# An attention kernel's query norm: the reciprocal root as a power on GpSimd, fed by a VectorE copy with the constant added

## The chip, the cores and the metric

The kernel runs on all eight cores of one Trainium2 chip, one sample of the batch per core, with no traffic between the cores. The metric is device time in microseconds, that of the slowest core; the profile shows one execution on that core, core 3.

The engines go by these names: PE is TensorE (matrix products, out into PSUM), DVE is VectorE, ACT is ScalarE, POOL is GpSimd, SP is SyncE. Each works through its own list of instructions in order and waits on semaphores that the others raise.

## What is computed

A two-layer diffusion backbone over 2048 latent tokens and 256 context tokens, 1024 wide. In each layer a combined projection feeds attention, a short convolution, a Fourier mixer and a pooling mixer; their gated sum is projected and added, and a gated feed-forward network with a convolution follows. The change lies in the norm of the query heads:

```python
def rmsnorm(x, g):
    y = xf * lax.rsqrt(jnp.mean(xf * xf, axis=-1, keepdims=True) + NORM_EPS)
    return (y * g).astype(x.dtype)

q = rmsnorm(z[..., OFF_Q:OFF_K].reshape(b, n, N_HEADS, HEAD_DIM), q_gain)
if rope is not None:
    q = apply_rope(q, cos, sin)     # q * cos + rotated(q) * sin
```

Each head has 64 columns. Scores are q times k over 8, softmax runs over all latent and context keys, and the product with v is divided by the sum of the exponentials. In layer 0 the context tokens go through the same mixers, without rotation.

## The kernel before, in words

Activations lie transposed: channels on the 128 partitions, tokens along the free axis, in tiles of 512 tokens (four latent ones, numbered 1 to 4) and one of 256 (the context, number 0). A query unit `h = ("q", l, j, ti)` is a pair of heads (128 channels) for one tile of layer `l`, so there are 16 units for the latent tokens of each layer, and in layer 0 four more, 256 wide, for the context.

The attention stage of a layer walks over chunks, one per query unit: `chunks_of` lists them, `pairs_of` the steps (`ci`, `ki`), 18 key tiles of 128 per latent chunk. In a step PE makes the scores of the two heads two steps ahead (`scores`, four PSUM banks), ACT takes their exponential in one instruction of 128x1024 (L1246), and PE multiplies it with the values. `beside` squeezes the query unit of the **next** chunk into the same steps (`next_head`):

- steps 0 to 7: one matmul each of the projection (`q_proj`);
- DVE copies it out (`q_copy`, L1488) and scales it to `y` (L1490); POOL squares the copy (`q_square`, L1713);
- step 10: PE rotates `y` (`q_rot`, bank 6), and averages the squares over each head with a matrix of ones (`q_ss`, bank 7: the mean square, `hss`);
- after the exponential of step 11, ACT turns the mean square into its reciprocal root, as the logarithm of mean square plus constant (L1120) and the exponential of minus half of that (L1123); both are in `rstd`, called by `q_rstd`, and go to the buffer `hr`;
- DVE multiplies `y` with the cosines (L1502) and its rotation with the sines (L1504), POOL adds the two (`rotate`, L1686), and DVE multiplies the sum with `hr` (L1507). That is the query unit. The scores of the next chunk's first step, which PE issues in step 16, wait for it.

In chunks 12 to 14 of layer 0 a second unit of width 256 for the context tokens is projected in steps 13 to 16 (`side_head`); its mean square is made in step 3 of the chunk after, its root after step 4 there, and its multiplication (L1511) stands on DVE behind the division of the chunk before (`quotient`, L1523 to L1534) and ahead of the copy of the next unit. The first unit of each layer, `("q", l, 0, 1)`, is made ahead of the loop, while nothing else runs. In chunks 0 to 11 of layer 0, `beside` also runs the matmuls of layer 1's modulation in steps 12 to 17 (`mod_steps`), whose weights POOL loads; DVE copies them out behind the query unit (`mod_block`).

The order on every engine is written out by hand; buffers (`rs` with two slots for `hr` and the divisors, `tf`, `tb`) are given out by `plan` in the order of the program.

Of the kernel before, what the change touches and what calls it, by code (L numbers as in the profile page):

```python
# [7 lines left out]
F32 = mybir.dt.float32  # L8
BF16 = mybir.dt.bfloat16
AF = mybir.ActivationFunctionType  # L10
ALU = mybir.AluOpType
# [8 lines left out]
EPS = 1e-6  # L20
# [185 lines left out]
class Book:  # L206
# [10 lines left out]
    def up(self, sem, *names, frees=(), step=1):  # L217
        n = self.level.get(sem.name, 0) + step
        self.level[sem.name] = n
        for k in names:  # L220
            self.stands[k] = (sem.name, n)
        for k in frees:
            self.ends.setdefault(k, []).append((sem.name, n))
        return sem, step

    def at(self, *name):
        return [self.first.stands[name]] if self.first else []

    def free(self, *names):
        return [x for k in names if k is not None for x in self.first.ends[k]] if self.first else []  # L230
# [46 lines left out]
CW = [256, 512, 512, 512, 512]  # L277
# [29 lines left out]
def chunks_of(l):  # L307

    out = []
    for seg in segs_of(l)[::-1]:  # L310
        kts = [0, 1] if seg == "ctx" else list(range(2, 18)) + [0, 1]
        for ti in tiles_of(seg):
            for j in range(4):
                out.append((ti, j, kts))
    return out
# [6 lines left out]
def next_head(l, ci):  # L322

    if ci < 15:
        return ("q", l, (ci + 1) % 4, 1 + (ci + 1) // 4)
    return ("q", l, 3, 0) if ci == 15 and l < DEPTH - 1 else None


def side_head(l, ci):

    return ("q", l, ci - 12, 0) if l < DEPTH - 1 and 12 <= ci < 15 else None
# [171 lines left out]
def build_once(first):  # L503
    nc = bass.Bass("TRN2", target_bir_lowering=False)
    book = Book(first)
    at, free, up = book.at, book.free, book.up
# [21 lines left out]
    with contextlib.ExitStack() as es:  # L528
        def sb(name, shape, dt):
            return es.enter_context(nc.sbuf_tensor(name, list(shape), dt))  # L530
# [20 lines left out]
        tb = sb("tb", [128, 2, 512], BF16)  # L551
        mreg = sb("mreg", [128, 6, 512], BF16)
        epsc = sb("epsc", [128, 1], F32)
        ps = es.enter_context(nc.psum_tensor("ps", [128, 8, 512], F32))
        banks = [ps[:, i, :] for i in range(8)]

# [2 lines left out]
        def signal(name):  # L559
# [11 lines left out]
        vec_done, norm_done, head_done, conv_done, quot_done, mul_done, res_done = (  # L571
            signal(n) for n in ("vec_done", "norm_done", "head_done", "conv_done", "quot_done", "mul_done", "res_done"))

        rot_done, sum_done = (signal(n) for n in ("rot_done", "sum_done"))
# [11 lines left out]
        ringp, tfp, rsp, tbp, mhp, wdp, rop, wbp, wop, sqp, krp = plan()  # L586
# [9 lines left out]

        def rs_at(name, W=512):
            return rs[:, rsp.slot[name], 0:W]

# [7 lines left out]
        def bank(*name):  # L607
            return banks[book.bank_of(*name)]
# [6 lines left out]
        def cols(ti):  # L615
            return slice(C0[ti], C0[ti] + CW[ti])
# [487 lines left out]
        def scalar_program(e):  # L1104
# [13 lines left out]
            def rstd(out, bk, W, pname, rname, prior):  # L1118
                act.wait_ge(at(*pname), at("eps"), prior)
                e.activation(out=out, in_=bk[:, 0:W], func=AF.Ln, bias=epsc[:, 0:1]).then_inc(  # L1120
                    *up(rstd_done, ("ln", rname), frees=[pname]))
                act.wait_ge(at("ln", rname))
                e.activation(out=out, in_=out, func=AF.Exp, scale=-0.5).then_inc(*up(rstd_done, rname))  # L1123
# [51 lines left out]
            for l in range(DEPTH):  # L1175
# [47 lines left out]
                for seg in segs_of(l):  # L1223
# [6 lines left out]
                    for ch in range(2):  # L1230
                        for ti in tiles_of(seg):
                            evac(pbuf[:, ch, cols(ti)], bank("pq", l, ch, ti)[:, 0:CW[ti]], ("pq", l, ch, ti), ("po", l, ch, ti),
                                 scale=small("pscale", l * 2 + ch))
                def q_rstd(h):
                    W = CW[h[3]]
                    rstd(rs_at(("hr", h), W), bank("hss", h), W, ("hss", h), ("hr", h), free(*rsp.prior[("hr", h)]))

                q_rstd(("q", l, 0, 1))
                chunks_l = chunks_of(l)
                for pi, (ci, ki) in enumerate(pairs_of(l)):  # L1240
                    ti, j, kts = chunks_l[ci]
                    W = CW[ti]
                    n = ("p", l, pi)
                    b0 = 2 * (pi % 2)
                    act.wait_ge(at("s", l, pi), free(*mhp.prior[n]))
                    e.activation(out=mh2_at(n)[:, :, 0:W], in_=ps[:, b0:b0 + 2, 0:W], func=AF.Exp, scale=0.125).then_inc(  # L1246
                        *up(exp_done, n, frees=[("s", l, pi, 0), ("s", l, pi, 1)]))
                    if ci and ki == 4 and side_head(l, ci - 1):
                        q_rstd(side_head(l, ci - 1))
                    if ki == 11 and next_head(l, ci):  # L1250
                        q_rstd(next_head(l, ci))

                def gate(c, ti, i):
                    n = ("gt", l, c, ti, i)
# [70 lines left out]
        def vector_program(e):  # L1325
            dve = Queue(e, sems)
# [77 lines left out]
                                           dst[:, c0:c0 + n - 1], ALU.mult, ALU.add).then_inc(*up(conv_done, name))  # L1404

            e.memset(epsc[:, :], EPS).then_inc(*up(vec_done, ("eps",)))
            e.memset(VA[:, :, 64:128], 1.0).then_inc(*up(vec_done, ("ones", 0)))
            def add_down(l, g, ti, dch):
                r = resid(ti, dch)
# [17 lines left out]
            for l in range(DEPTH):  # L1427
# [65 lines left out]
                def q_turn(h):  # L1493
                    _, _, j, ti = h
                    W = CW[ti]
                    y, hr = tb_at(("y", h), W), rs_at(("hr", h), W)
                    dst = big[:, j, cols(ti)]
                    dve.wait_ge(at("y", h))
                    if ti > 0:
                        t1, t2 = tf_at(("t1", h), W), tf_at(("t2", h), W)  # L1500
                        dve.wait_ge(at("rope", l, ti), free(*tfp.prior[("t1", h)]))
                        e.tensor_tensor(t1, y, ropeq[:, 0, :], ALU.mult).then_inc(*up(head_done, ("t1", h), frees=[("y", h)]))  # L1502
                        dve.wait_ge(at("hrot", h), free(*tfp.prior[("t2", h)]))
                        e.tensor_tensor(t2, bank("hrot", h)[:, 0:W], ropeq[:, 1, :], ALU.mult).then_inc(  # L1504
                            *up(head_done, ("t2", h), frees=[("hrot", h)] + ([("rope", l, ti)] if j == 3 else [])))
                        dve.wait_ge(at("t12", h), at("hr", h))
                        e.tensor_tensor(dst, t1, hr, ALU.mult).then_inc(  # L1507
                            *up(head_done, ("qT", l, j, ti), frees=[("t1", h), ("hr", h)]))
                    else:
                        dve.wait_ge(at("hr", h))  # L1510
                        e.tensor_tensor(dst, y, hr, ALU.mult).then_inc(  # L1511
                            *up(head_done, ("qT", l, j, ti), frees=[("y", h), ("hr", h)]))
# [154 lines left out]
        def gpsimd_program(e):  # L1667
            pool = Queue(e, sems)
# [6 lines left out]
            def load_mod(l, blk):  # L1675
                load(("wmod", l, blk), wmod_d[l, blk].rearrange("p k c -> p (k c)"))
# [4 lines left out]
            def rotate(h):  # L1681
                W = CW[h[3]]
                if h[3] > 0:
                    t1 = tf_at(("t1", h), W)
                    pool.wait_ge(at("t1", h), at("t2", h))
                    e.tensor_tensor(t1, t1, tf_at(("t2", h), W), ALU.add).then_inc(*up(rot_done, ("t12", h), frees=[("t2", h)]))  # L1686
# [13 lines left out]
            for l in range(DEPTH):  # L1700
# [8 lines left out]
                def q_square(h):  # L1709
                    W = CW[h[3]]  # L1710
                    qc = tf_at(("qc", h), W)
                    pool.wait_ge(at("qc", h), free(*tbp.prior[("hsq", h)]))
                    e.tensor_tensor(tb_at(("hsq", h), W), qc, qc, ALU.mult).then_inc(*up(sum_done, ("hsq", h), frees=[("qc", h)]))  # L1713

                for blk in mods_in(l, 0):
                    load_mod(l + 1, blk)
                def load_br(c):
                    n = ("wbr", l, c)
                    pool.wait_ge(free(*wbp.prior[n]))
                    if c == 0:  # L1720
                        pool.wait_ge(at("pb", l, 1, 16))
                    if c == 1:
                        pool.wait_ge(free(("rope", l, 4)))
                    e.dma_start(out=wbr_at(l, c), in_=wbr_d[l, c].rearrange("p k c -> p (k c)")).then_inc(
                        *up(wbr_in[wbp.slot[n]], n, step=16))
# [23 lines left out]
                                *up(sum_done, n, frees=[("t2", l, c, ti, i), ("acc", l, c, ti)]))  # L1749

                q_square(("q", l, 0, 1))
                rotate(("q", l, 0, 1))
                for ci in range(len(chunks_of(l))):
                    if next_head(l, ci):
                        q_square(next_head(l, ci))
                        rotate(next_head(l, ci))
                    if side_head(l, ci):
                        q_square(side_head(l, ci))
                    if ci == 0:
                        load_br(0)  # L1760
                    for blk in mods_in(l, ci + 1):
                        load_mod(l + 1, blk)
# [154 lines left out]
```

## Time and profile before

| what | value |
|---|---|
| median of three runs | 2985.15 us (2976.70 to 2986.77) |
| span of the profiled execution, core 3 | 2978.3 us |
| spans of the eight cores | 2966.2 to 2978.3 us |
| PE busy | 2702.6 us, 91% |
| DVE busy | 1832.0 us, 62% |
| ACT busy | 1467.3 us, 49% |
| POOL busy | 469.5 us, 16% |
| attention loops | about 300 to 642 us (layer 0), 1780 to 2095 us (layer 1) |

The page gives the share of busy time of each engine over the whole span; the windows give it for a stretch. The timeline lists instructions with their start, their length, and in brackets the idle time of that engine just ahead of them and who ended it. An engine's idle time counts only where the chain that sets the end runs through it.

### The profile page before, as it was taken

How to read it: one execution, taken by the hardware profiler on the slowest of the kernel's cores; microseconds unless marked ns; L12 is line 12 of the kernel's file. 1: busy time of each engine (PE TensorE's matmuls, PEld its weight loads, DVE VectorE, ACT ScalarE, POOL GpSimd, SP SyncE). 2: the span in 40 equal slices, each digit the busy share in tenths (PEclk: the TensorE clock that was granted, in tenths of full speed). 3: DMA queues.
4: the chain of work that ended last, by engine and by line, in shares of the span. 5: the costliest groups of instructions: out<-in, count | busy, mean ns of one | idle time of the engine just before them, and what ended most of it. 6: DMA issues, size and time to landing. Idle time of an engine off the chain costs nothing.

```text
span 2978.3 us, 44258 instructions; the slowest of 8 cores (2966.2 to 2978.3 us)
## 1 busy us (share of the span) xinstructions
PE 2702.6 (91%) x14156; PEld 1225.3 (41%) x14156; DVE 1832.0 (62%) x2473; ACT 1467.3 (49%) x2128; POOL 469.5 (16%) x507
## 2 busy tenths in 40 slices
PE   4669899989999989999986789999999999999996
PEld 3336233225455445554543352222444433444443
DVE  0513455555446679888897234555445568888897
ACT  5614899952222653332227349999322265333235
POOL 0100111123443310000000001111343330000000
PEclk8779999989999999999998899999999999999998
DMA  9451233021121031220210310000221203122202
GB/s 215 90 126 33 51 54 53 15 40 29 35 45 27 9 62 31 42 37 15 36 30 15 87 19 9 4 4 15 45 45 26 45 16 59 20 43 43 43 15 114
DMA packets 44158, 129.86 MB, mean 44 GB/s; under 512 B 4384, under 2 KB 5536, under 8 KB 43936
## 3 DMA queue, kind: packets, MB, share of 16 engines
q0 software_dynamic: 31264, 94.52, 18.5%
q1 hardware_dynamic: 12672, 32.50, 3.4%
q8 instruction: 124, 2.03, 0.3%
q14 instruction: 98, 0.80, 0.1%
HBM read 213.12 MB, written 8.39 MB: 74 GB/s over the span
## 4 chain that ended last, share of the span: by engine, by line
PE 81%; ACT 6%; DMA 5%; DVE 4%; issue 3%; POOL 0%; DVEq 0%; ACTq 0%; SPq 0%; POOLq 0%
PE ps L732 80%; DMA big<-x 2%; ACT mreg L1246 2%; DMA mreg<-dftl 2%; DVE tf L1523 1%; DMA ring<-wmod 1%; ACT hT L1137 1%; ACT hT L1116 1%; ACT hT L1263 1%; PE ps L820 0%; ACT mreg L1116 0%; ACT L1120 0%; PE ps L1090 0%; DVE KTt L1637 0%; DMA out<-hT 0%
## 5 line engine op out<-in xcount | busy, mean ns | idle before, releaser
L732 PE MATMUL ps<-hT,ring 128*128 128x512 bf16 (+1 forms) x6416 | 1447.4, 371 | 23.9 <-ACT hT L1263 7.8
L732 PEld LDWEIGHTS ps<-hT,ring 128*128 128x128 bf16 x6416 | 630.1, 99 | 720.8 <-issue 57.9
L1246 ACT ACTIVATE mreg<-ps 128x1024 bf16<-128x1024 f32 (+1 forms) x584 | 561.6, 1025 | 56.9 <-PE ps L732 47.3
L1256 ACT ACTIVATE tb<-ps 128x512 bf16<-128x512 f32 (+1 forms) x288 | 164.4, 573 | 484.5 <-PE ps L732 472.3
L1149 ACT ACTIVATE pbuf<-ps 128x512 bf16<-128x512 f32 (+1 forms) x396 | 218.5, 570 | 356.4 <-PE ps L732 272.2
L732 PE MATMUL ps<-mreg,VA 128*128 128x512 bf16 (+1 forms) x1168 | 359.2, 385 | 32.6 <-DVE tf L1523 32.3
L1412 DVE SCALAR_TENSOR_TENSOR latT<-ps,vecs,latT 128x512 f32<-128x512 f32 x384 | 281.5, 746 | 83.3 <-PE ps L732 82.9
L1569 DVE TENSOR_TENSOR tf<-ps,tb 128x512 f32<-128x512 f32 (+1 forms) x216 | 142.8, 661 | 281.3 <-ACT tb L1256 115.3
L732 PE MATMUL ps<-big,KTt 64*128 64x512 bf16 (+1 forms) x1168 | 228.9, 387 | 35.6 <-ACT mreg L1246 27.6
L732 PE MATMUL ps<-big,mreg 128*128 128x512 bf16 (+1 forms) x864 | 228.2, 373 | 23.6 <-DVE big L1643 23.1
L1742 POOL TENSOR_TENSOR rs<-rs,tf 128x512 f32<-128x512 f32 (+1 forms) x144 | 173.5, 1205 | 385.7 <-DVE tf L1569 384.9
L1286 ACT ACTIVATE big<-big 128x1280 bf16<-128x1280 bf16 (+1 forms) x88 | 97.8, 1112 | 262.3 <-DVE big L1637 262.1
L732 PE MATMUL ps<-big,VA 128*128 128x512 bf16 (+1 forms) x720 | 197.0, 366 | 0.2 <-DVE big L1643 0.2
L1560 DVE SCALAR_TENSOR_TENSOR latT<-ps,vecs,latT 128x512 f32<-128x512 f32 x256 | 171.8, 742 | 0.2 <-PE ps L732 0.2
L732 PEld LDWEIGHTS ps<-big,KTt 64*128 64x128 bf16 x1168 | 59.4, 93 | 250.2 <-issue 248.9
L732 PE MATMUL ps<-big,cbt 128*128 128x512 bf16 (+1 forms) x608 | 160.5, 368 | 0.0
L732 PEld LDWEIGHTS ps<-mreg,VA 128*128 128x128 bf16 x1168 | 69.1, 97 | 176.1 <-issue 175.6
L732 PEld LDWEIGHTS ps<-big,mreg 128*128 128x128 bf16 x864 | 85.0, 99 | 119.1 <-issue 28.9
L1149 ACT ACTIVATE big<-ps 128x512 bf16<-128x512 f32 (+3 forms) x145 | 72.0, 536 | 116.0 <-PE ps L732 78.0
L1632 DVE SCALAR_TENSOR_TENSOR big<-pbuf,smalls_sb,big 128x1281 bf16<-128x1281 bf16 (+1 forms) x88 | 118.8, 1350 | 7.7
L1632 DVE SCALAR_TENSOR_TENSOR KTt<-pbuf,smalls_sb,KTt 128x1281 bf16<-128x1281 bf16 (+1 forms) x88 | 118.6, 1348 | 4.6
L1637 DVE SCALAR_TENSOR_TENSOR KTt<-pbuf,smalls_sb,KTt 128x1281 bf16<-128x1281 bf16 (+1 forms) x88 | 118.8, 1350 | 3.7
(119 smaller groups left out, 2544.5 us busy)
## 6 DMA issues: line engine op xcount, KB each, us to landing
ring<-wmod POOLq DMA_DIRECT2D x48, 512.0 KB, 5.4
ring<-win POOLq DMA_DIRECT2D x48, 512.0 KB, 7.2
ring<-wup POOLq DMA_DIRECT2D x44, 512.0 KB, 5.3
big<-x SPq DMA_DIRECT2D x4, 2048.0 KB, 21.0
mreg<-dftl SPq DMA_DIRECT2D x32, 256.0 KB, 3.0
out<-hT SPq DMA_DIRECT2D x4, 2048.0 KB, 7.6
mreg<-wdn POOLq DMA_DIRECT2D x24, 256.0 KB, 6.8
cbt<-wbr POOLq DMA_DIRECT2D x16, 320.0 KB, 8.3
```

The lines of the kernel that those rows point to most:

```text
L732: ins = e.matmul(out, a, b, start=start and i == 0, stop=stop and i == n - 1)
L1116: e.activation(out=sq_at(n, W), in_=resid(ti, k), func=AF.Square).then_inc(*up(sq_done, n))
L1149: e.activation(out=out, in_=in_, func=AF.Identity, **kw).then_inc(*up(evac_done, name, frees=[pname]))
L1246: e.activation(out=mh2_at(n)[:, :, 0:W], in_=ps[:, b0:b0 + 2, 0:W], func=AF.Exp, scale=0.125).then_inc(*up(exp_done, n, frees=[("s", l, pi ...
L1256: e.activation(out=tb_at(n, CW[ti]), in_=bank("g", l, c, ti, i)[:, 0:CW[ti]], func=AF.Sigmoid).then_inc(*up(gate_done, n, frees=[("g", l, ...
L1286: e.activation(out=hid(j)[:, c], in_=hid(j)[:, c], func=AF.Silu).then_inc(*up(silu_done, ("sl", l, j, p)))
L1412: e.scalar_tensor_tensor(r, bank("dp", l, g, ti, dch)[:, 0:CW[ti]], vecs[:, l, 0 if ti else 1, 5, dch:dch + 1], r, ALU.mult, ALU.add).then ...
L1560: e.scalar_tensor_tensor(r, bank("ob", l, c, ti, dch)[:, 0:CW[ti]], vecs[:, l, s, 2, dch:dch + 1], r, ALU.mult, ALU.add).then_inc(*up(res_ ...
L1569: e.tensor_tensor(out, bank("bo", l, c, ti, i)[:, 0:W], tb_at(("gt", l, c, ti, i), W), ALU.mult).then_inc(*up(mul_done, ("gb", l, c, ti, i ...
L1632: e.scalar_tensor_tensor(dst[:, a1:b], u[:, a1 - 1:b - 1], smalls[:, o:o + 1], dst[:, a1:b], ALU.mult, ALU.add).then_inc(*up(conv_done, (" ...
L1637: e.scalar_tensor_tensor(dst[:, z0:b - 1], u[:, z0 + 1:b], smalls[:, o + 2:o + 3], dst[:, z0:b - 1], ALU.mult, ALU.add).then_inc(*up(conv_ ...
L1742: e.tensor_tensor(acc, acc, t2, ALU.add).then_inc(*up(sum_done, ("ga", l, c, ti, i), frees=[("t2", l, c, ti, i)]))
```

## The change

ACT's `q_rstd` goes. DVE adds the constant to the mean square and copies it from PSUM to `hr`, at the head of `q_turn`, ahead of the products with cosines and sines. POOL raises `hr` to the power minus one half in place, as an operation of two tensors whose second is one column, broadcast. The power stands in POOL's order right behind the squaring of the same unit and ahead of `rotate`; for a context unit it stands at the head of the following chunk. The norm of keys and of the residual stream keeps ACT's two instructions.

```diff
+        mhalf = sb("mhalf", [128, 1], F32)
 # ACT
-                def q_rstd(h):
-                    W = CW[h[3]]
-                    rstd(rs_at(("hr", h), W), bank("hss", h), W, ("hss", h), ("hr", h), free(*rsp.prior[("hr", h)]))
-
-                q_rstd(("q", l, 0, 1))
...
-                    if ci and ki == 4 and side_head(l, ci - 1):
-                        q_rstd(side_head(l, ci - 1))
-                    if ki == 11 and next_head(l, ci):
-                        q_rstd(next_head(l, ci))
 # DVE
+            e.memset(mhalf[:, :], -0.5).then_inc(*up(vec_done, ("mhalf",)))
...
                     dst = big[:, j, cols(ti)]
+                    dve.wait_ge(at("hss", h), free(*rsp.prior[("hr", h)]))
+                    e.tensor_scalar(hr, bank("hss", h)[:, 0:W], EPS, None, ALU.add).then_inc(*up(head_done, ("ms", h), frees=[("hss", h)]))
                     dve.wait_ge(at("y", h))
 # POOL
+                def q_rstd(h):
+                    W = CW[h[3]]
+                    hr = rs_at(("hr", h), W)
+                    pool.wait_ge(at("ms", h), at("mhalf"))
+                    e.tensor_tensor(hr, hr, mhalf[:, 0:1].to_broadcast([128, W]), ALU.pow).then_inc(*up(sum_done, ("hr", h)))
...
                 q_square(("q", l, 0, 1))
+                q_rstd(("q", l, 0, 1))
                 rotate(("q", l, 0, 1))
                 for ci in range(len(chunks_of(l))):
+                    if ci and side_head(l, ci - 1):
+                        q_rstd(side_head(l, ci - 1))
                     if next_head(l, ci):
                         q_square(next_head(l, ci))
+                        q_rstd(next_head(l, ci))
                         rotate(next_head(l, ci))
```

## Rows read from the trace of the kernel before

**Rows 1.** The page, part 1: busy time, share, instructions of engines.

```profile
PE 2702.6 (91%) x14156; PEld 1225.3 (41%) x14156; DVE 1832.0 (62%) x2473; ACT 1467.3 (49%) x2128; POOL 469.5 (16%) x507
```

**Rows 2.** Windows of the attention loops of layer 0 and layer 1.

```profile
core 3: us, PE busy (x) PEld busy (x) DVE busy (x) ACT busy (x) POOL busy (x), PEclk, DMA share, GB/s
319.00:560.00 241.00, 223.36 (x1362) 77.08 (x1360) 138.11 (x193) 223.85 (x241) 40.12 (x46) 1.00 0.31 54
...
1796.00:2095.00 299.00, 274.07 (x1236) 73.59 (x1234) 156.28 (x175) 278.90 (x303) 36.77 (x30) 1.00 0.04 8
```

**Rows 3.** Timeline of one chunk of layer 0: start us, us, engine, line, operation.

```profile
356.40 0.68 DVE L1504 TENSOR_TENSOR tf<-ps,cbt 128x512 f32<-128x512 f32 x1
356.50 0.69 ACT L1120 ACTIVATE rs<-ps,epsc 128x512 f32<-128x512 f32 x1
...
357.23 1.26 POOL L1686 TENSOR_TENSOR tf<-tf 128x512 f32<-128x512 f32 x1 [1.89 <-DVE tf L1504]
...
358.66 0.69 DVE L1507 TENSOR_TENSOR big<-tf,rs 128x512 bf16<-128x512 f32 x1 [1.58 <-POOL tf L1686]
358.97 0.39 PE L732 MATMUL ps<-big,KTt 64*128 64x512 bf16 x2 [0.77 <-ACT mreg L1246]
...
362.85 0.39 PE L732 MATMUL ps<-big,KTt 64*128 64x512 bf16 x2
...
364.92 1.29 DVE L1523 COPY tf<-ps 128x512 f32<-128x512 f32 x2 [0.58 <-PE ps L732]
```

**Rows 4.** Timeline of one chunk of layer 1.

```profile
1872.42 0.69 ACT L1120 ACTIVATE rs<-ps,epsc 128x512 f32<-128x512 f32 x1
...
1874.88 0.39 PE L732 MATMUL ps<-big,KTt 64*128 64x512 bf16 x2 [0.90 <-ACT mreg L1246]
...
1878.68 0.39 PE L732 MATMUL ps<-big,KTt 64*128 64x512 bf16 x2
```

**Rows 5.** Timeline of the first query unit of layer 0, ahead of the loop.

```profile
297.86 0.69 ACT L1120 ACTIVATE rs<-ps,epsc 128x512 f32<-128x512 f32 x1 [3.03 <-PE ps L732]
...
300.12 0.69 DVE L1507 TENSOR_TENSOR big<-tf,rs 128x512 bf16<-128x512 f32 x1 [1.58 <-POOL tf L1686]
300.96 1.13 PE L732 MATMUL ps<-big,KTt 64*128 64x512 bf16 x4 [3.19 <-DVE big L1507]
```

**Rows 6.** Groups by line and form: busy us, mean ns, idle ahead.

```profile
L1530 DVE RECIPROCAL rs<-rs 128x512 f32<-128x512 f32 x32 | 107.3, 3352 | 3.3
...
L1686 POOL TENSOR_TENSOR tf<-tf 128x512 f32<-128x512 f32 x40 | 50.7, 1267 | 152.0 <-DVE tf L1383 98.8 <-DVE tf L1504 53.1
...
L1120 ACT ACTIVATE rs<-ps,epsc 128x512 f32<-128x512 f32 x48 | 33.2, 692 | 8.8 <-PE ps L732 8.7
...
L1123 ACT ACTIVATE rs<-rs 128x512 f32<-128x512 f32 x48 | 30.3, 631 | 4.4
...
L1488 DVE COPY tf<-ps 128x512 f32<-128x512 f32 x32 | 22.1, 692 | 76.0 <-PE ps L732 76.0
...
L1488 DVE COPY tf<-ps 128x256 f32<-128x256 f32 x4 | 1.7, 424 | 13.6 <-PE ps L732 13.6
```

**Rows 7.** Granted clock (column PEclk) in windows after gaps of PE.

```profile
301.00:305.00 4.00, 3.70 (x12) 0.89 (x12) 0.00 (x0) 2.90 (x3) 0.00 (x0) 0.50 0.00 0
305.00:309.00 4.00, 4.00 (x12) 0.76 (x10) 0.00 (x0) 2.05 (x2) 0.00 (x0) 0.53 0.00 0
...
630.00:636.00 6.00, 1.70 (x8) 0.55 (x8) 5.70 (x8) 0.57 (x1) 0.00 (x0) 0.50 0.00 0
```

**Rows 8.** Timeline: one gap of PE at the end of layer 0's attention.

```profile
634.30 0.70 PE L732 MATMUL ps<-mreg,VA 128*128 128x256 bf16 x2 [5.29 <-DVE tf L1523]
```

**Rows 9.** Timeline of DVE in chunk 13 of layer 0: context unit, then next copy.

```profile
573.54 0.42 DVE L1511 TENSOR_TENSOR big<-tb,rs 128x256 bf16<-128x256 bf16 x1
...
575.23 0.69 DVE L1488 COPY tf<-ps 128x512 f32<-128x512 f32 x1 [1.26 <-PE ps L732]
```

## The prediction

> **What bounds the kernel now.** I read the page's busy shares first: PE is busy 91% of the span, ACT 49%, POOL 16% [rows 1]. These are averages over stages, so the next view is the windows of the two attention loops, the only places where the removed instructions ran inside a loop. There PE and ACT are both near full: 223.4 and 223.9 us of 241 in layer 0, 274.1 and 278.9 of 299 in layer 1; POOL is busy 40 and 37 us, DVE about half [rows 2]. So neither PE nor ACT alone is the bound; they take turns inside a chunk, and the timeline of a chunk has to say where one waits for the other.
>
> It does. After the mean square of the next query unit is there, ACT runs the logarithm (start 356.50, 0.69 us) and the exponential (0.63 us on average) between two exponentials of scores, and PE, which needs those, stands idle for 0.77 us in layer 0 and 0.90 us in layer 1 [rows 3, 4, 6]. That stall is what the change can remove. The same timeline shows the other thing that matters: when the query unit is ready and when it is wanted. In the chunk of rows 3 the last product starts at 358.66 and ends at 359.35; the scores of the next chunk's first step, the first use of it, start at 362.85. So the unit is ready 3.5 us early. This is the slack that the new route may use up.
>
> **The change, part by part.**
>
> *Removed from ACT.* A full-width unit frees 0.69 + 0.63 = 1.32 us of ACT [rows 6]. What of it lies on the path is PE's stall. Chunks 0 to 11 of layer 0 have the modulation's matmuls in those steps and stall 0.77 us, the 18 others that prepare a latent unit (3 in layer 0, 15 in layer 1) 0.90 us [rows 3, 4], a pattern that repeats. 12 x 0.77 + 18 x 0.90 = 25 us at most. Behind this stall PE itself is late next, since it is about as full as ACT [rows 2], so the gain has a floor of nothing and a ceiling of 25 us.
>
> *Added to DVE.* 36 steps, 32 of 128x512 and 4 of 128x256, each a read of PSUM in f32 and a write to SBUF in f32. The nearest row is the copy of the same shape, 692 ns, and 424 ns at width 256 [rows 6]. DVE is not near full [rows 2]. But the step stands ahead of the cosine and sine products, and those now wait for the mean square; that costs nothing as long as the power takes longer than these two products, and otherwise under 1 us out of the 3.5 us of slack.
>
> *Added to POOL: the power.* No row of this trace shows it. Its low end is the plain operation of the same shape on the same engine, 1.27 us [rows 6]; below that it can't fall, as it reads and writes the same 512 elements per partition. For the other side, the nearest row of a harder function without a table is DVE's reciprocal: 3352 ns against 692 for a copy of that shape, 4.84 times [rows 6]. At that ratio one hard function on POOL would be 1.267 x 4.84 = 6.1 us. A power is a logarithm, a product and an exponential, so two hard functions; if they share one read and write, 1.27 + 2 x 4.87 = 11.0 us. A far end is two polynomials of eight steps, each step at the price of a plain operation: 16 x 1.27 = 20.3 us. All of these are estimates from those rows. I take the middle of one and two hard functions, **8.5 us**, because POOL's plain operation already takes 1.8 times DVE's product of that shape (1.26 against 0.69 us) [rows 3], so that its time is in part transport that a longer calculation would share; 1.27 and 20.3 stay as the ends.
>
> A rule of the Trainium skill speaks against this move: in "ScalarE: Activation LUTs", section "Rules for kernel authors", functions such as exp and sqrt are for ScalarE, as the only option. This trace agrees as far as it goes, since ACT does logarithm and exponential at 692 and 631 ns, no dearer than a copy [rows 6]; it has no function of that kind on POOL. By the rule the step stays on ACT and the time stays as it was.
>
> *The new chain.* It starts where ACT's logarithm started, when the mean square is there. Copy 0.69, handing over from DVE to POOL 0.15 (L1504 ends at 357.08, L1686 starts at 357.23), power P, then `rotate`, which now stands behind the power, 1.27, handing back 0.17 (358.49 to 358.66), product 0.69, on to PE 0.15 (300.81 to 300.96) [rows 3, 5, 6]. That is 3.12 + P. From 356.50 it ends at 359.62 + P against a need at 362.85; in layer 1 from 1872.42 at 1875.54 + P against 1878.68 [rows 3, 4]. So the power is hidden up to 3.2 us, fully with the gain up to about 2.3, and each further microsecond is paid in every chunk: PE stands at the first scores of the next chunk with everything else of that chunk behind it in its queue, and ACT has no scores to work on. On DVE the last product waits, and behind it the modulation copies and the division of the finished chunk; on POOL `rotate` and the weight loads of the next chunk wait, whose data is not needed before step 12 there, so that they cost nothing.
>
> There are 15 such hand-overs from chunk to chunk in each layer, 30 in all. The unit made in layer 0's chunk 15 is for the context and is not needed at once.
>
> *The sum at P = 8.5.*
> - 30 hand-overs x (8.5 - 3.2) = 159 us. The gain of the first part is inside this: with the chain as the bound, ACT's freed time is worth nothing.
> - PE now stands still some 6 us per chunk (5.3, and the 0.8 it reaches the place earlier). In this trace the granted clock was at half, 1.2 instead of 2.4 GHz, in the window around a gap of 5.3 us [rows 7, 8], and after a gap of 3.2 us it was 0.50 and 0.53 for the 8 us that followed [rows 5, 7], which loses 3.9 us of PE's work. The projection of the next unit runs right after the gap, so a good part lands on the chain; between 0 and 3.9 I take 2 us: 30 x 2 = 60 us.
> - The first unit of each layer has nothing beside it. Before, 300.96 - 297.86 = 3.10 us from mean square to scores [rows 5]; now 3.12 + P, so all of P is added: 2 x 8.5 = 17 us.
> - Three context units: DVE reaches them at 573.54, then copy 0.42, hand-overs 0.32, power at half width 4.25, product 0.42, so 578.95, where the next copy used to start at 575.23 [rows 6, 9]. 3 x 3.7 = 11 us.
>
> Together +247 us. On the profiled execution that is 2978.3 + 247 = 3225 us of span; the median of the runs lies 6.9 us above that span, so **3232 us**.
>
> **The rivals.**
>
> *The power is about as quick as a plain operation.* POOL has the room: it is busy 16% [rows 1]. With P from 1.3 to 2.3 us the chain ends before the scores want it, ACT's 1.32 us are gone and PE's stall with them: -25 us, +4 for the two first units, together -21: 2964 us. Speaking for it: it is one instruction over one full tensor. Against it: no function of this kind on this engine has a row, and the one hard function that has one off ACT takes 4.8 times a copy [rows 6]. The Trainium skill's "GPSIMD Engine Reference", section 4.1, has operations of one input at roughly line rate there, and the power's second operand is a single column; by that this rival holds, and only a run can tell. It decides from P = 2.9 us downward, where the gain still covers the first units and the context units.
>
> *The stall goes but PE is late at once, or the power just fits.* With P near 3 us, or with PE as full as the windows have it [rows 2], the freed ACT time finds nobody waiting: 2985 us within 9.
>
> *The power is far dearer.* At the far end of 20.3 us: 30 x 17.1 = 513, clock 60, first units 41, context units 3 x 9.6 = 29, together +643: 3628 us. For it: the engine's price for one plain step [rows 6]; against it: steps of one function need not each read and write memory.
>
> *The change keeps the clock up.* If the half-clock stretches don't come, or their loss falls where PE waits anyway, the forecast loses its 60 us: 3172 us. It is part of the forecast's own range.
>
> **How the numbers follow.** The forecast (P from 3.5 to some 20 us, slower) gets 0.74, the far dearer power beyond 3630 us 0.04, the quick power 0.14, no change 0.08. About 0.3%, 9 us, is what a measurement can tell from no change. Faster 0.14, same 0.08, slower 0.78. The sum is steep in P, some 30 us per microsecond, and P is the number that I don't have; so the range goes from the quick power to the far end, 2960 to 3625. The forecast's own range is 3000 to 3625.
>
> **What would show it right or wrong.** In the profile after: a new POOL group of 32 instructions of full width at the power's line with mean P, which decides everything, over 3.2 us for a slower kernel; DVE's last product (L1507 before) waiting for POOL for P + 1.4 us instead of 1.58; a new idle time of PE ahead of the scores, some 30 times, put down to that product; ACT idle once per chunk for as long; granted clock below 1.00 in the attention windows. If P is right and the time isn't, the clock term or the 3.2 us of slack was wrong: then the chunk period, 20 us before, is longer by something else than P - 3.2. If P is under 2.3 us and the time stays, the removed stall was not the bound.

## The result, and the profile after

The changed kernel takes 5711.48 us against 2985.96 us: a ratio of 1.912, interval 1.908 to 1.917. It is slower, as forecast, but by 2726 us where 247 were forecast, and far outside the range, which ended at 3625 us. In some executions the cores of one die show a lower granted clock and a longer span; ratios here are of executions without that.

The page of after, part 1, answers to [rows 1]; under it the groups of POOL by form that carry the new line (line, engine, operation, shape, count, then busy us and mean ns, then idle time ahead of them).

```profile
PE 2746.0 (48%) x13900; PEld 1229.2 (22%) x14156; DVE 1839.4 (32%) x2510; ACT 1439.6 (25%) x2056; POOL 3264.6 (57%) x543
...
L1716 POOL TENSOR_TENSOR rs<-rs,mhalf 128x512 f32<-128x512 f32 x32 | 2631.9, 82248 | 56.2 <-DVE rs L1492 56.2
L1716 POOL TENSOR_TENSOR rs<-rs,mhalf 128x256 f32<-128x256 f32 x4 | 164.5, 41124 | 30.2 <-DVE rs L1492 30.2
```

PE, DVE and ACT are busy within 44 us of what they were before; POOL went from 469.5 to 3264.6 us of busy time, and the 36 powers hold 2796 us of it. One power of 128x512 takes 82.25 us, 65 times the 1.267 us of POOL's plain sum [rows 6], where the prediction took 8.5 us. At half the width it takes half, 41.12 us.

The waits of after (who waited for whom: us in total, times, longest) show where the other engines stand meanwhile.

```profile
ACT mreg L1242 <- PE ps L733: 2825.2, 174, 92.2
DVE big L1502 <- POOL tf L1681: 2643.9, 32, 83.0
PE ps L733 <- DVE big L1502: 2566.5, 32, 85.8
```

This is the chain of the prediction, read backwards: ACT has no scores, PE waits 32 times for the query unit (the last product, now L1502), and that product waits for POOL's sum, which stands behind the power. One chunk of layer 1 in the timeline of after:

```profile
3416.64 0.69 DVE L1492 TENSOR_SCALAR rs<-ps 128x512 f32<-128x512 f32 x1 [1.66 <-PE ps L733]
...
3417.47 82.26 POOL L1716 TENSOR_TENSOR rs<-rs,mhalf 128x512 f32<-128x512 f32 x1 [1.60 <-DVE rs L1492]
3417.85 0.68 DVE L1499 TENSOR_TENSOR tf<-ps,cbt 128x512 f32<-128x512 f32 x1
3499.72 1.25 POOL L1681 TENSOR_TENSOR tf<-tf 128x512 f32<-128x512 f32 x1
3501.15 0.69 DVE L1502 TENSOR_TENSOR big<-tf,rs 128x512 bf16<-128x512 f32 x1 [82.61 <-POOL tf L1681]
3501.98 0.61 PE L733 MATMUL ps<-big,KTt 64*128 64x512 bf16 x2 [80.19 <-DVE big L1502]
```

From the mean square (3416.64) to the scores (3501.98) it is 85.34 us: 82.26 for the power and 3.08 for everything else, where the prediction had 3.12 + P. PE stands idle for 80 us ahead of the scores. The granted clock after such a gap, in windows of the chunk before that one, whose first scores start at 3301.49 after PE had stood idle for 85.81 us (columns as in [rows 2]):

```profile
3301.50:3304.00 2.50, 2.20 (x8) 0.45 (x9) 0.00 (x0) 1.80 (x2) 0.00 (x0) 0.50 0.00 0
3304.00:3306.00 2.00, 2.00 (x6) 0.42 (x7) 0.00 (x0) 1.09 (x2) 0.00 (x0) 0.50 0.00 0
3306.00:3308.00 2.00, 2.00 (x6) 0.39 (x5) 0.00 (x0) 1.08 (x2) 0.00 (x0) 0.52 0.00 0
3308.00:3312.00 4.00, 3.84 (x19) 1.11 (x18) 0.00 (x0) 3.79 (x4) 0.00 (x0) 1.00 0.00 0
```

PE runs at half clock (0.50 to 0.52) for some 6.5 us after the gap; half clock also stood around the gaps of before [rows 7, 8].

One place that the sum had left out shows at the end of layer 0's attention. The last context unit, made in chunk 15, isn't needed at once, but its product stands on DVE ahead of the division of chunk 15, so that PE waits for the copies that free its banks:

```profile
2024.51 41.12 POOL L1716 TENSOR_TENSOR rs<-rs,mhalf 128x256 f32<-128x256 f32 x1 [1.26 <-DVE rs L1492]
...
2065.73 0.43 DVE L1506 TENSOR_TENSOR big<-tb,rs 128x256 bf16<-128x256 bf16 x1 [41.36 <-POOL rs L1716]
...
2066.90 0.37 PE L733 MATMUL ps<-mreg,VA 128*128 128x256 bf16 x1 [34.27 <-DVE tf L1518]
```

### The profile page after: what moved, and what is told of

Same layout as the page of the kernel before. It is cut to its first block, busy times and chain, and to the rows that moved or that the text cites. A ratio compares the mean times of both kernels' runs of the same rounds, so it can differ in the third digit from the quotient of the medians.

```text
span 5711.1 us, 43919 instructions; the slowest of 8 cores (5701.6 to 5711.1 us)
## 1 busy us (share of the span) xinstructions
PE 2746.0 (48%) x13900; PEld 1229.2 (22%) x14156; DVE 1839.4 (32%) x2510; ACT 1439.6 (25%) x2056; POOL 3264.6 (57%) x543
## 4 chain that ended last, share of the span: by engine, by line
issue 47%; PE 40%; POOL 4%; DVE 3%; ACT 3%; DMA 2%; DVEq 0%; ACTq 0%; SPq 0%; POOLq 0%
PE ps L733 40%; POOL rs L1716 3%; ACT mreg L1242 1%; DMA big<-x 1%; DMA mreg<-dftl 1%; POOL tf L1681 1%; DMA ring<-wmod 1%; DVE tf L1518 0%; DVE big L1502 0%; ACT hT L1138 0%; ACT hT L1117 0%; PE ps L1091 0%; DVE rs L1525 0%; ACT hT L1255 0%; DVE tf L1497 0%
## 5 line engine op out<-in xcount | busy, mean ns | idle before, releaser
L1716 POOL TENSOR_TENSOR rs<-rs,mhalf 128x512 f32<-128x512 f32 (+1 forms) x36 | 2796.4, 77678 | 86.4 <-DVE rs L1492 86.4
L733 PE MATMUL ps<-big,KTt 64*128 64x512 bf16 (+1 forms) x1168 | 252.3, 428 | 2568.6 <-DVE big L1502 2566.5
L1502 DVE TENSOR_TENSOR big<-tf,rs 128x512 bf16<-128x512 f32 x32 | 22.2, 693 | 2643.9 <-POOL tf L1681 2643.9
L733 PE MATMUL ps<-mreg,VA 128*128 128x512 bf16 (+1 forms) x1119 | 383.5, 419 | 59.4 <-DVE tf L1518 49.9
L1708 POOL TENSOR_TENSOR tb<-tf 128x512 bf16<-128x512 f32 (+1 forms) x36 | 40.7, 1131 | 425.3 <-DVE tf L1481 425.3
L1668 POOL DMA_DIRECT2D ring<-wup x44 | 23.9, 547 | 423.0 <-PE ps L733 423.0
L1668 POOL DMA_DIRECT2D ring<-win x48 | 26.3, 553 | 199.3 <-PE ps L733 199.3
L1668 POOL DMA_DIRECT2D ring<-wmod x48 | 26.8, 560 | 192.9 <-PE ps L733 164.3
```

The lines of the kernel that those rows point to most:

```text
L733: ins = e.matmul(out, a, b, start=start and i == 0, stop=stop and i == n - 1)
L1668: e.dma_start(out=ring_at(name)[:, 0:n], in_=src).then_inc(*up(ring_in[ringp.slot[name]], name, step=16))
L1716: e.tensor_tensor(hr, hr, mhalf[:, 0:1].to_broadcast([128, W]), ALU.pow).then_inc(*up(sum_done, ("hr", h)))
```

## The experiments

The theory after the result: the whole loss is the price of the power, laid on a chain that was read rightly, and the rest of the change does what was expected of it. The rivals are a cost of the new order by itself, a loss that is no straight line in the price, and a price that belongs to the form in which the power was written. Ratios are to the kernel before, run on the same chip; times worked out from them take 2986 us for it. The edits leave out the signals that an instruction raises for the other engines.

### A plain operation in place of the power

```diff
-  e.tensor_tensor(hr, hr, mhalf[:, 0:1].to_broadcast([128, W]), ALU.pow)
+  e.tensor_tensor(hr, hr, mhalf[:, 0:1].to_broadcast([128, W]), ALU.mult)
```

> The power is replaced by a plain product of the same two operands at the same place, so the root is not computed and the output is not the reference's; everything else of the change stays. Theory (the price of the power is the whole loss, and the rest of the change works as the prediction had it): the POOL operation takes about 1.3 us, PE's stall behind ACT's root (0.77 to 0.90 us, 30 times) goes, time 2964 us (2960 to 2975), 0.7% faster than before. Rival 1 (PE is late at once): 2986 us within 9. Rival 2 (the new order on DVE and POOL costs by itself, whatever the power's price): over 2995 us.

Measured: ratio 0.9936, interval 0.9907 to 0.9964, so 2967 us. First the POOL group by form, then rows of the timeline of layer 1:

```profile
L1716 POOL TENSOR_TENSOR rs<-rs,mhalf 128x512 f32<-128x512 f32 x32 | 43.2, 1349 | 56.4 <-DVE rs L1492 56.4
```

```profile
1837.49 0.69 DVE L1492 TENSOR_SCALAR rs<-ps 128x512 f32<-128x512 f32 x1 [1.66 <-PE ps L733]
1838.33 1.35 POOL L1716 TENSOR_TENSOR rs<-rs,mhalf 128x512 f32<-128x512 f32 x1 [1.60 <-DVE rs L1492]
1839.64 1.26 POOL L1681 TENSOR_TENSOR tf<-tf 128x512 f32<-128x512 f32 x1
1841.07 0.69 DVE L1502 TENSOR_TENSOR big<-tf,rs 128x512 bf16<-128x512 f32 x1 [1.69 <-POOL tf L1681]
```

PE's waits over the whole span (us, times, longest), first one line of the kernel before, then two with the plain operation:

```profile
PE ps L732 <- ACT mreg L1246: 27.9, 35, 1.1
...
PE ps L733 <- ACT mreg L1242: 0.9, 3, 0.3
PE ps L733 <- DVE big L1502: 9.4, 2, 4.9
```

Nothing of the change but the operation differs, and it is now faster than before. In the loops PE never waits for the last product, which ends at 1841.76 in this chunk (the two waits for it are those of the first units); PE's waits for ACT's score exponentials fall from 27.9 us in 35 waits to 0.9 us in 3. So the moved copy, the new place of the two products on DVE and the longer queue on POOL cost nothing visible, and ACT's 1.32 us per unit are worth some 19 us (11 to 28) when nothing takes their place. Rivals 1 and 2 fall.

### The power on 53 of 512 columns

```diff
+  n = 53 if W == 512 else 26
-  e.tensor_tensor(hr, hr, mhalf[:, 0:1].to_broadcast([128, W]), ALU.pow)
+  e.tensor_tensor(hr[:, 0:n], hr[:, 0:n], mhalf[:, 0:1].to_broadcast([128, n]), ALU.pow)
```

> The power is raised on the first 53 of 512 columns (26 of 256) alone, the rest of the mean square stays as it is; the output is not the reference's. At 82.25 us for 512 columns this is 8.5 us, the price that the prediction took. Theory (the prediction's sum was right but for the price): power 8.5 us, about 30 hand-overs x (8.5 - 3.2 + 0.4 to 2 us for the clock and hand-over) + 28, 3190 to 3232 us. Rival 1 (a gap of some 6 us leaves the clock up): 3172 us with a granted clock of 1.00 in the chunks. Rival 2 (the loss of the change is no straight line in the price, but has a large fixed part): over 3260 us.

Measured: ratio 1.0876, interval 1.0835 to 1.0917, so 3248 us. The group by form, then one chunk of layer 1, then windows of both loops:

```profile
L1717 POOL TENSOR_TENSOR rs<-rs,mhalf 128x53 f32<-128x53 f32 x32 | 291.9, 9123 | 56.1 <-DVE rs L1492 56.1
```

```profile
2005.26 0.61 PE L733 MATMUL ps<-big,KTt 64*128 64x512 bf16 x2 [7.03 <-DVE big L1502]
2020.44 0.69 DVE L1492 TENSOR_SCALAR rs<-ps 128x512 f32<-128x512 f32 x1 [1.66 <-PE ps L733]
2021.28 9.11 POOL L1717 TENSOR_TENSOR rs<-rs,mhalf 128x53 f32<-128x53 f32 x1 [1.60 <-DVE rs L1492]
2030.36 1.25 POOL L1681 TENSOR_TENSOR tf<-tf 128x512 f32<-128x512 f32 x1
2031.79 0.69 DVE L1502 TENSOR_TENSOR big<-tf,rs 128x512 bf16<-128x512 f32 x1 [9.46 <-POOL tf L1681]
2032.62 0.61 PE L733 MATMUL ps<-big,KTt 64*128 64x512 bf16 x2 [7.02 <-DVE big L1502]
```

```profile
330.00:560.00 230.00, 175.34 (x980) 57.19 (x978) 99.84 (x141) 152.51 (x154) 107.83 (x43) 0.86 0.23 41
1830.00:2330.00 500.00, 378.98 (x1786) 119.89 (x1783) 181.58 (x224) 294.61 (x328) 183.69 (x50) 0.84 0.04 8
```

The power took 9.12 us here, 0.6 more than its columns alone would make of it, and the time lies 16 us above the end of the expected range, which is the prediction's 3232. With 9.12 us, and 4.48 measured at half width, the prediction's sum gives 178 for the hand-overs, 60 for the clock, 18 for the first units and 12 for the context units, together 268 us; measured are 262 (249 to 274). So with a power near the price it had assumed, the prediction's sum comes out. The period of a chunk is 27.36 us (2005.26 to 2032.62) against 19.87 in the kernel before: 7.49 more, of which 9.11 - 3.2 = 5.91 are the power's. The other 1.6 us go with PE's gap of 7 us and a granted clock of 0.84 in the loop; that the clock is their cause is read from these windows, and the next run bears it out. Rival 1 (clock stays up) falls; rival 2 (a large fixed part) too.

### The power on 20 of 512 columns

The edit is the same with 20 and 10 columns.

> The power on the first 20 of 512 columns (10 of 256) alone; the output is not the reference's. By the price per column 3.2 us, the point at which the prediction's chain ends just when the next chunk's scores want the query unit. Theory: within 12 us of the kernel before (2986), PE's idle time at that place between 0 and 0.5 us. Rival (the slack is smaller, as the hand-overs are longer beside a power): 2996 to 3020 us, PE waiting for the last product in each chunk. Rival (a short power costs more than its columns): the POOL operation over 4 us, and over 3010 us.

Measured: ratio 1.0139, interval 1.0103 to 1.0174, so 3028 us: 42 us over the kernel before (31 to 52), where the theory gave at most 12. Group by form, and the wait of PE (us, times, longest):

```profile
L1717 POOL TENSOR_TENSOR rs<-rs,mhalf 128x20 f32<-128x20 f32 x32 | 123.4, 3856 | 55.8 <-DVE rs L1492 55.8
```

```profile
PE ps L733 <- DVE big L1502: 60.5, 32, 7.4
```

The theory missed since the power took 3.86 us and not 3.2. From 20 and 53 columns, (9123 - 3856) / 33 = 160 ns per column, and 0.66 us come on top of 20 columns. With 3.86 the sum gives 30 x 0.66 = 20, first units 8, context units 4, together +32. PE does wait in each chunk, as the first rival had it, but the dearer power accounts for the wait, with the slack as before (below). The second rival, that a short power costs more than its columns, holds, though the power stays just under the 4 us that it named.

The granted clock in the loops is 1.00, with one stretch at half clock. Three hand-overs of layer 1, and a window behind the first of them:

```profile
1831.88 0.39 PE L733 MATMUL ps<-big,KTt 64*128 64x512 bf16 x2 [1.77 <-DVE big L1502]
1853.38 0.39 PE L733 MATMUL ps<-big,KTt 64*128 64x512 bf16 x2 [1.79 <-DVE big L1502]
1873.87 0.39 PE L733 MATMUL ps<-big,KTt 64*128 64x512 bf16 x2 [1.76 <-DVE big L1502]
```

```profile
1833.00:1835.00 2.00, 2.00 (x6) 0.39 (x5) 0.17 (x1) 1.42 (x2) 0.00 (x0) 0.50 0.70 129
```

The gap ahead of the scores is the same in all three, but after the first the clock fell to half, and that chunk takes 21.50 us; the next takes 20.49 at full clock. That is 0.62 more than the 19.87 of before, and the power accounts for 3.86 - 3.2 = 0.66 of it. So where the clock stays up nothing is left over, and one stretch at half clock, here about 3 us, goes with 1.01 us on the chain.

### The sum of the rotated products ahead of the power

```diff
-  q_rstd(next_head(l, ci))
   rotate(next_head(l, ci))
+  q_rstd(next_head(l, ci))
```

The same two lines change places for the first unit of a layer.

> The change as it is, but with POOL adding the two rotated products ahead of the power rather than behind it. Theory (the loss is the length of one chain, power and then sum and then product): the chain is shorter by the sum's 1.26 us and a hand-over in 32 units, 40 to 60 us less than the changed kernel, 5650 to 5672 us. Rival (POOL's total work is the bound, not the chain's order): 5711 us within 9.

Measured: ratio 1.930, interval 1.925 to 1.934: slower than the change itself (1.908 to 1.917). The medians lie 31 us apart, 5742.63 and 5711.48 us, where 40 to 60 us less were expected. Both the theory and the rival missed. One chunk of its timeline:

```profile
3434.99 0.69 DVE L1492 TENSOR_SCALAR rs<-ps 128x512 f32<-128x512 f32 x1 [1.66 <-PE ps L733]
...
3435.60 0.68 DVE L1497 TENSOR_TENSOR tf<-tb,cbt 128x512 f32<-128x512 bf16 x1
3436.20 0.68 DVE L1499 TENSOR_TENSOR tf<-ps,cbt 128x512 f32<-128x512 f32 x1
3437.02 1.26 POOL L1681 TENSOR_TENSOR tf<-tf 128x512 f32<-128x512 f32 x1 [2.80 <-DVE tf L1499]
3438.25 81.94 POOL L1716 TENSOR_TENSOR rs<-rs,mhalf 128x512 f32<-128x512 f32 x1
...
3521.13 0.61 PE L733 MATMUL ps<-big,KTt 64*128 64x512 bf16 x2 [80.98 <-DVE big L1502]
```

My expectation was wrong, not the chain: sum and power stand on the same engine, so the sum's 1.26 us is in the chain in either order. What the new order adds is that the sum waits for the two products on DVE, which stand behind the copy: the power starts 3.26 us after the copy (3438.25 - 3434.99) against 0.83 in the change. From the copy to the scores it is 86.14 us against 85.34, and 0.80 us in 32 units make 26 of the 31 us. The order of the change, power first, was the better one.

### Other forms of the power

```diff
-  e.tensor_tensor(hr, hr, mhalf[:, 0:1].to_broadcast([128, W]), ALU.pow)
+  if j == 0:   e.tensor_tensor(hr[0:1], hr[0:1], mhalf[0:1, 0:1].to_broadcast([1, W]), ALU.pow)
+  elif j == 1: e.tensor_tensor(hr[0:16], hr[0:16], mhalf[0:16, 0:1].to_broadcast([16, W]), ALU.pow)
+  elif j == 2: e.tensor_tensor(hr, hr, mhalf[:, 1:2].to_broadcast([128, W]), ALU.pow)
+  else:        e.tensor_tensor(hr, hr, hr, ALU.pow)
```

> The POOL operation takes another form for each of the four query units of a tile, at the same place as the power; the output is not the reference's. Unit 0: the power on partition 0 alone. Unit 1: on partitions 0 to 15. Unit 2: all 128 partitions, exponent 2 instead of minus one half. Unit 3: all 128, the exponent a full tensor (the mean square itself) instead of one broadcast column. The changed kernel shows 82.25 us for 512 columns. Theory (the power is a software routine with a price per column, and a core of POOL works on its partitions one after another): 16 partitions cost as much as 128, 82 us, one partition some 5 us; exponent and broadcasting change little. Rival 1 (partitions in step): one partition costs 82 us as well. Rival 2 (the price hangs on the exponent or on the broadcast operand): unit 2 or unit 3 well under 82 us, and then another form would have been cheap.

Measured: 5715.85 us, one execution. Its groups by form (L1719 is unit 0, L1721 unit 1, L1723 unit 2 with a column of 2.0, L1725 unit 3):

```profile
L1723 POOL TENSOR_TENSOR rs<-rs,mhalf 128x512 f32<-128x512 f32 x8 | 658.0, 82252 | 13.9 <-DVE rs L1493 13.9
L1725 POOL TENSOR_TENSOR rs<-rs 128x512 f32<-128x512 f32 x8 | 658.0, 82251 | 14.0 <-DVE rs L1493 14.0
L1721 POOL TENSOR_TENSOR rs<-rs,mhalf 16x512 f32<-16x512 f32 x8 | 658.0, 82246 | 13.5 <-DVE rs L1493 13.5
L1719 POOL TENSOR_TENSOR rs<-rs,mhalf 1x512 f32<-1x512 f32 x8 | 658.0, 82244 | 14.7 <-DVE rs L1493 14.7
```

One partition costs as much as 128; the exponent 2 as much as minus one half; a full tensor of exponents as much as one broadcast column. Of what was varied, only the number of columns changes the price. Rival 1 (partitions in step) holds, and my theory of partitions worked off one after another falls; rival 2 (another form would have been cheap) falls too, for the two forms tried.

### The root on VectorE

If the price of the power is all that went wrong, a root off ACT that fits into the slack should gain what the plain operation gained. DVE can make one in four steps, as an approximation; the edit to the kernel before, besides the removal on ACT (`MAGIC` is 0x5f1ffff9, `C1` 0.703952253, `C2` 2.38924456; `ms` is the mean square in PSUM):

```diff
+  t = bank("hrot", h)[:, 0:W] if h[3] else bank("hss", h)[:, 256:512]
...
+  e.tensor_scalar(hr.bitcast(I32), ms.bitcast(I32), -0.5, MAGIC, ALU.mult, ALU.add)
+  e.scalar_tensor_tensor(t, ms, EPS, hr, ALU.add, ALU.mult)
+  e.scalar_tensor_tensor(t, t, -C1, hr, ALU.mult, ALU.mult)
+  e.scalar_tensor_tensor(hr, t, C1 * C2, hr, ALU.add, ALU.mult)
   e.tensor_tensor(dst, t1, hr, ALU.mult)
```

> From the kernel before: ACT's root of a query unit goes, POOL gets nothing; DVE makes the root in four steps behind the cosine and sine products: a first guess from the bits of the mean square (multiplied by minus one half and added to a constant, as integers), and one step of Newton's method with the constant added on the way, in the PSUM bank of the rotated product; relative error of the root up to 0.07%. POOL's sum of the two products runs beside it. Theory (the change failed at the power's price alone, and a root off ACT that ends inside 3.2 us of slack gains what the plain operation gained): four steps of about 0.69 to 0.75 us, 3.0 us where copy, power and sum took 2.1 + P, so about 0.1 to 0.9 us sooner than the plain operation's chain; 2960 to 2970 us against 2985. Rival (DVE's 2.8 us more per chunk push the division or the next copy late, or PE is late at once): 2986 us or more.

Measured: ratio 0.9934, interval 0.9902 to 0.9966, so 2966 us: faster than both kernels, with a ratio like the plain operation's. The four steps by form, and one wait of PE:

```profile
L1497 DVE SCALAR_TENSOR_TENSOR ps<-ps,rs 128x512 f32<-128x512 f32 x32 | 22.4, 700 | 3.3
L1494 DVE SCALAR_TENSOR_TENSOR ps<-ps,rs 128x512 f32<-128x512 f32 x32 | 22.4, 700 | 3.4
...
L1499 DVE SCALAR_TENSOR_TENSOR rs<-ps,rs 128x512 f32<-128x512 f32 x32 | 22.1, 692 | 3.3
...
L1492 DVE TENSOR_SCALAR rs<-ps 128x512 int32<-128x512 int32 x32 | 21.8, 681 | 0.0
```

```profile
PE ps L735 <- DVE ps L1494: 8.1, 12, 0.7
```

The steps take 0.68 to 0.70 us each, so 2.8 us per unit of an engine that was half idle. The wait is new: the mean square's bank is read a little longer than by ACT's logarithm, and in layer 0 the modulation's matmuls want that bank.

### The same, with the modulation a step later

The first block of modulation matmuls moves from steps 12 to 14 to steps 13 and 14.

> The root on VectorE as in the run before, and the first block of layer 1's modulation matmuls moved from steps 12 to 14 to steps 13 and 14 of a chunk (8 matmuls each instead of 6, 5, 5), since PE waited there 12 times for the mean square's bank, 8.1 us in all. Theory (that wait was on the path): it is gone, 8 us less than the run before, ratio to the kernel before about 0.990 to 0.992. Rival (PE is as late a step further on): 0.993 to 0.994 again, with the idle time of PE put down to ACT or to the next chunk instead.

Measured: ratio 0.9921, interval 0.9891 to 0.9951, so 2962 us. That wait is gone from the trace, and PE waits for no step of the root in the loops. The two intervals of the ratio overlap almost wholly, but the spans of the cores decide whether its 8 us are gained. Over the dies whose cores all had a granted clock of 0.962 or more in an execution, the median span is 2957.9 us with the wait (2955.6 to 2961.6) and 2947.7 without it (2944.2 to 2952.1), while the kernel before has 2970.8 and 2971.4 on the same two chips. So some 10 us are gained, and the theory holds; the later modulation without the new root was not run. By the same measure the plain operation gains 24.6 us (2946.5 against 2971.1) and the root on VectorE 13, then 24 with the later modulation; the power on 20 columns loses 32 (3003.1 against 2971.1), as the sum has it.

## Why the prediction was wrong, point by point

*The price of the power* is the step that failed. "I take the middle of one and two hard functions, 8.5 us", with 20.3 us as the far end; it measured 82.25 us, 9.7 times the value and 4 times the far end. The value was built from DVE's reciprocal and the far end from plain POOL operations, rows of other operations, and no row showed that the power's price lies near them. The runs put in its place 0.16 us per column and about 0.6 us on top for short ones. Why a column costs that much stays open.

*The chain and its slack* were right. 3.08 + P was measured for 3.12 + P, and the shortened powers show the same slack: the plain operation (1.35 us) is hidden, 3.86 us costs 42 us in all, 9.12 us costs 262. One sign was read a little wrong: DVE's last product was to wait for P + 1.4 us, and it waits 82.61 us, P + 0.36, since DVE is still at the products with cosines and sines when the power starts.

*The gain of ACT's freed time* was right: 25 us at most less 4 for the first units was forecast for a quick operation; 19 us (11 to 28) came with the plain one by the ratio, 24.6 by the spans.

*The clock* was set a little high: 2 us per hand-over, while the chunk with 53 columns leaves 1.6 us and the changed kernel 1.4 (below), and where the clock stays at 1.00, with 20 columns, nothing is left over.

*One term was missing*: the fourth context unit. The prediction put it at nothing, as the unit "is not needed at once". Its deadline is late, but DVE's order puts the division behind it, which cost PE 34 us in the changed kernel.

With the measured price, the sum on the spans reads: 30 x (82.25 - 3.2) = 2372, first units 2 x 82.25 = 164, three context units 3 x 40.6 = 122, the fourth 34; together 2692 of the 2733 us between the spans 2978.3 and 5711.1. The 41 us left are 1.4 us for each of 30 hand-overs, near the 1.6 that go with the half clock.

*The rivals.* What came is the far dearer power, to which the prediction gave 0.04 beyond 3630 us, at four times its far end. The quick power did not come, and the clock did not stay up, other than in nearly all of the run with 20 columns. The Trainium skill's "GPSIMD Engine Reference", section 4.1, has, in its row on elementwise add, multiply and max, operations of one input at roughly line rate there. The power, whose second operand is a single column, took 82.25 us where the sum of two tensors took 1.26, so the measurement decides against carrying that row over to it. The rule of the Trainium skill's "ScalarE: Activation LUTs", section "Rules for kernel authors", which keeps exp and sqrt on ScalarE, would have kept the time as it was; the trace bears out that the power, at 82.25 us, has no place on POOL, though a root made of plain steps (four of 0.68 to 0.70 us) did have one on DVE.

*The chances* (0.78 for slower) had the side right. The range was bounded by rows that don't bound it: its upper end should have stood much further out for an operation of which the trace shows nothing.

## What to carry to other kernels

Before moving a function to another engine, measure its one instruction there; rows of other operations don't bound it, and here the far end built from them was short by a factor of four. The slack up to a deadline, read from the timeline as the time between "ready" and "wanted", tells how dear the moved step may be (here about 3 us, of which a plain step used 1.35), and with each run's measured price put in, it gave the time within some 10 us for prices from 1.35 to 9.12 us. An engine that is about half idle in the stage can take a root in a few ordinary steps (four of 0.7 us on VectorE) and give the gain that the special operation lost, here for a root that is an approximation.

## What the runs showed of the hardware that I had not expected

- GpSimd's power in f32: 82.25 us for 512 columns, 41.12 for 256, 9.12 for 53, 3.86 for 20. At 512 columns it takes the same for 1, 16 and 128 partitions, for exponents minus one half and 2, and for a broadcast and a full tensor of exponents.
- After the gap of 85.81 us PE ran at half clock (0.50 to 0.52 in the windows) for some 6.5 us, and with gaps of 7 us per chunk the clock over the loops was 0.84 and 0.86. With gaps of 1.3 to 1.8 us per chunk the granted clock stayed at 1.00 but for one stretch, behind a gap of 1.77 us, at 0.50; the same gap in the chunks after it left the clock at 1.00.
- VectorE's operation on f32 bits read as integers (128x512 int32, 681 ns, out of PSUM) costs what a copy does (691 ns).
